# A hybrid decoder step on one core: the order of the first loads, and where the old caches are copied

## The chip, the cores and the metric

The kernel runs on one core of one Trainium2 chip. The metric is the device time of one execution in microseconds (us); smaller is better. The five engines are called here as the profile calls them: PE (TensorE, matmuls; PEld its weight loads), ACT (ScalarE), DVE (VectorE), POOL (GpSimd) and SP (SyncE, which here only issues DMAs). SPq, ACTq and POOLq are their instruction queues; an engine runs its own instructions strictly in program order and waits for others on semaphores.

## What is computed

One layer of a decoder for 576 tokens (512 of a prompt, 64 of samples), width 2048, all in 32 bits. Cut to what matters for this change:

```
h = RMSNorm(x) * ln1
q_a, k_a, v_a, q_r, k_r, v_r, g_r, gate_a, gate_r = split(h @ w_in)
... window attention (the samples with the old caches cache_k, cache_v), retention, gates, w_o ...
x = x + PEER(RMSNorm(x) * ln2)       # product-key experts
x = x + sigmoid(RMSNorm(x) * ln_ple @ w_ple_gate) * (p @ w_ple_proj)
y = RMSNorm(x) * ln_final
new caches of the samples = last 128 rows of [old cache, new keys or values]
```

So 120 of the 128 rows of each old cache are copied unchanged to the outputs `kc` and `vc`, from memory to memory.

## The kernel before, in words

All tensors lie feature-major: `x` is 16 slices k of 128 features by 576 tokens. Every product keeps nearly full precision by splitting each operand in a high part (`h_hi`, `w_hi`, rounded by ACT) and a low part (`h_lo`, `w_lo`, the rest, by DVE), and summing three matmuls: high by high, low by high, high by low. The weights come in blocks of 512 KB (128 by 1024), two for each output tile of 128 features: block 2t holds the slices 0 to 7, block 2t+1 the slices 8 to 15. There are two buffers for raw blocks and two for their parts, so block b uses slot b mod 2. Blocks are loaded by SP (lines 325 to 349): the first two at once (line 348), each later one when DVE has made the low part of the block two before it (semaphore `s_lo`). ACT's split(b) (lines 627 to 632) waits for the load and, from block 2 on, for PE to have used the block two before (`s_used`); DVE's split(b) (lines 1027 to 1031) follows it.

The first norm is not waited for. At the beginning PE multiplies x times the norm's weights alone, and the first five tiles are multiplied by the token's factor when they leave PSUM. ACT makes the high parts (`unscaled`, line 636), DVE the low parts (`unscaled_low`, line 1054), slice by slice as the x tiles land. ACT's program begins with split(0), split(1), the wait for the norm's weights (line 671), then the 16 slices with a wait for each pair's x tile (line 674) and split(2) behind the tenth slice; then 16 squares for the sum of squares, with split(3), split(4) and split(5) among them. DVE's program begins in the same way (lines 1088 to 1099). PE begins with tile 0 (lines 1876 to 1881): for each slot it waits for the block's low part, for each slice for `h_done`. A matmul with the matrix `ones` sums the squares over the partitions (`summed_squares`, line 1848), within tile 2.

POOL issues at the beginning, one behind the other (lines 410 to 422): `ones`, the four norms' weights `lns`, the eight x tiles of 576 KB (two slices each), seven small tables, the copies of the old caches (lines 418 and 419; 960 KB each), two more tables. Then it waits for the end of the first norm (line 424), and issues the rotary tables, a mask and the first keys and values of the old caches for the attention (lines 425 to 443). Between, ACT issues the relaying of the expert rows (`relay`, lines 664 to 667), which runs beside the first stage of the layer.

What orders the work around the change is the program order of each engine, written out by hand, and the semaphores; there is no planner.

Of the kernel before, what the change touches and what calls it, by code (L numbers as in the profile page):

```python
# [29 lines left out]
NP_TOK, NB_S, NS_S = 512, 8, 8  # L30
# [116 lines left out]
def at_step(base, loops, scale=1):  # L147

    v = base
    for reg, per in loops:  # L150
        v = reg * (per * scale) + v
    return v
# [6 lines left out]
def build(nc, d, o):  # L159
    ctx = ExitStack()  # L160
    with ctx:
# [3 lines left out]
        def at(name, shape, dt, offset):  # L165
            size = 4
            for s in shape[1:]:
                size *= s
            assert offset % 4 == 0 and base + offset + size <= limit, (name, offset, size, limit - base)
            return nc.alloc_sbuf_tensor_at(name, shape, dt, offset=base + offset)  # L170
# [64 lines left out]
        s0 = [at(f"s0_{t}", [P, NB_S, P], F32, offset) for t, offset in enumerate((rK, rS, rS + 4096, rR))]  # L235
# [49 lines left out]
        def v_slot(b):  # L285

            q = b % 4
            return (raw[:, q], whi[:, q], wlo[:, q]) if q < 2 else (raw2[:, q - 2], whi2[:, q - 2], wlo2[:, q - 2])
# [14 lines left out]
        def ring_b(t):  # L303
            return PS[:, 4 + 2 * (t % 2):6 + 2 * (t % 2), 0:TH]


        names = """raw0 raw1 hi lo used free_a free_b vt const ones x0 x1 x2 x3 x4 x5 x6 x7 x_again s0 s0_out gn0 gn1 gab0 gab1 gin0 gin1
            p p_done spill0 spill1 gput0 gput1 out win_out kv_out sp_out chain passed passed_pe passed_act
            hk ms rt hf hhi h_done rope tr_k tr_v trf_k trf_v
            as_mm as_m as_e as_p as_t as_tc as_o as_of bs_mm bs_m bs_e bs_p bs_t bs_tc bs_o bs_of  # L310
# [6 lines left out]
        S = {n: ctx.enter_context(nc.semaphore("s_" + n)) for n in names}  # L317
# [5 lines left out]
        @block.sync  # L323
        def _(sp):
            def loads(b0, b1, skip=0):

                with sp.Fori(0, (b1 - b0) // 2) as i:
                    for u in range(2):
                        sp.wait_ge(s_lo, i * 2 + (b0 + u - 1))
                        sp.dma_start(raw[:, u].rearrange("p m c -> p (m c)"), d["w"][i * 2 + (b0 + u + skip)]  # L330
                                     ).then_inc(s_raw[u], 16)

            def value_load(b, loops=()):

                bl = [(r, 8 * n) for r, n in loops]
                sp.dma_start(v_slot(b)[0].rearrange("p m c -> p (m c)"), d["w"][at_step(W_V + b, bl)]
                             ).then_inc(S[f"v_raw{b % 4}"], 16)

            def gated_inputs(g, u, loops=()):

                sp.dma_start(gl[:, u], d["asp"][bass.ds(at_step(GRP * g, [(r, GRP * n) for r, n in loops]), GRP), :, 0:TD]
                             .rearrange("c p t -> p c t")).then_inc(S[f"gl{u}"], 16)
                sp.dma_start(g_in[:, u].rearrange("p b i t -> p b (i t)"),
                             d["g_scr"][0:ND, :, bass.ds(at_step(GRP * g, [(r, GRP * n) for r, n in loops]), GRP)]
                             .rearrange("b j i t -> j b (i t)")).then_inc(S[f"gin{u}"], 16)

            for u in range(2):
                sp.dma_start(raw[:, u].rearrange("p m c -> p (m c)"), d["w"][u]).then_inc(s_raw[u], 16)
            loads(2, B_PG - 16)

            sp.wait_ge(S["g_ev"], 8 * ND + 2)
            for u in range(2):
                sp.wait_ge(S[f"gput{u}"], 16 * ((ND + 1 - u) // 2))
                sp.wait_ge(S[f"asp{u}"], 16 * 4)
            for g in range(2):
                gated_inputs(g, g)
            loads(B_PG - 16, B_PG)


            for b in range(2):  # L360
                sp.wait_ge(s_lo, B_PG + b - 1)
                value_load(b)
            sp.wait_ge(s_used, B_PG)
            for b in range(2, 4):
                value_load(b)
            for u in range(2):
                sp.wait_ge(S[f"asp{u}"], 16 * (PRE // 2))

            def values(g, loops=(), more=True):

                bl = [(r, 8 * n) for r, n in loops]
                for j in range(8):
                    if more and j == 2:

                        sp.wait_ge(S["gat"], at_step(GRP * (g + 1), [(r, GRP * n) for r, n in loops]))
                        gated_inputs(g + 2, g % 2, loops)
                    b = 8 * g + j + 4
                    sp.wait_ge(S["v_lo"], at_step(b - 3, bl))
                    value_load(b, loops)

            with sp.Fori(0, (NG - 2) // 2) as i:
                for g in range(2):
                    values(g, [(i, 2)])
            values(NG - 2, more=False)
            for b in range(NV - 4, NV):
                sp.wait_ge(S["v_lo"], b - 3)
                value_load(b)

            for u in range(2):
                sp.wait_ge(S["v_lo"], NV - 3 + u)  # L390
                sp.dma_start(raw[:, u].rearrange("p m c -> p (m c)"), d["w"][B_PG + SKIP + u]).then_inc(s_raw[u], 16)
            loads(B_PG + 2, N_BLOCKS, SKIP)

            for n in range(KD // 2):
                sp.wait_ge(S["yd"], 2 * n + 2)
                sp.dma_start(o["y"][:, 2 * n:2 * n + 2], x[:, 2 * n:2 * n + 2]).then_inc(S["out"], 16)

            sp.wait_ge(S["out"], 16 * (KD // 2))
            sp.wait_ge(S["win_out"], 32)
            sp.wait_ge(S["kv_out"], 32)  # L400
            sp.wait_ge(S["sp_out"], 16)
            for u in range(2):
                sp.wait_ge(S[f"spill{u}"], 16 * (N_SPILL // 2))
                sp.wait_ge(S["s0_out"], 64)
# [2 lines left out]
        @block.gpsimd  # L407
        def _(pool):
            const, out = S["const"], S["win_out"]
            pool.dma_start(ones[:], d["ones"]).then_inc(S["ones"], 16)  # L410
            pool.dma_start(lns[:], d["lns"]).then_inc(S["ones"], 16)
            for q in range(8):
                pool.dma_start(x[:, 2 * q:2 * q + 2], d["xT"][:, 2 * q:2 * q + 2]).then_inc(S[f"x{q}"], 16)
            for dst, name in ((ident, "ident"), (iota, "iota"), (ln_ret, "ln_ret"), (sink_q, "sink_q"),
                              (sink_r, "sink_r"), (sub_k, "sub_k"), (cdec, "cdec")):
                pool.dma_start(dst[:], d[name]).then_inc(const, 16)

            pool.dma_start(o["kc"], d["cache_k"][:, NS_S:]).then_inc(out, 16)
            pool.dma_start(o["vc"], d["cache_v"][:, NS_S:]).then_inc(out, 16)

            for dst, name in ((mask_p, "mask_p"), (kdec, "kdec")):
                pool.dma_start(dst[:], d[name]).then_inc(S["tabf"], 16)
# [1 line left out]
            pool.wait_ge(S["h_done"], 2 * KD)  # L424
            for dst, name in ((cos_t, "cos"), (sin_t, "sin")):
                pool.dma_start(dst[:], d[name]).then_inc(S["tabr"], 16)

            def keys(b):

                if b >= 2:  # L430
                    pool.wait_ge(S["bs_mm"], b - 1)
                pool.dma_start(ck[:, b % 2], d["ckT"][:, b]).then_inc(S[f"ck{b % 2}"], 16)
# [193 lines left out]
        def _(act):  # L626
            def split(b, loops=()):

                act.wait_ge(s_raw[b % 2], at_step(16 * (b // 2 + 1), loops, 8))
                if b >= 2:  # L630
                    act.wait_ge(s_used, at_step(b - 1, loops))
                nc.scalar.activation(whi[:, b % 2], raw[:, b % 2], ACT.Copy).then_inc(s_hi, 1)  # L632
# [35 lines left out]

            split(0)
            split(1)  # L670
            act.wait_ge(S["ones"], 32)
            for k in range(KD):
                if k % 2 == 0:
                    act.wait_ge(S[f"x{k // 2}"], 16)
# [348 lines left out]
        def _(dve):  # L1023
# [3 lines left out]
            def split(b, loops=()):  # L1027

                dve.wait_ge(s_hi, at_step(b + 1, loops))
                v.tensor_tensor(wlo[:, b % 2], raw[:, b % 2], whi[:, b % 2].bitcast(F32), ALU.subtract  # L1030
                                ).then_inc(s_lo, 1)
# [55 lines left out]

            split(0)
            split(1)
            dve.wait_ge(S["ones"], 32)  # L1090
            for k in range(KD):
                unscaled_low(0, k)
                if k == 9:
# [714 lines left out]
        def _(pe):  # L1808
# [37 lines left out]
                        ins.then_inc(s_used if k == 7 else S["hk"], 1)  # L1846

            def summed_squares(r, b0):
                pe.wait_ge(S["ssq"], (KD - 1) * (r + 1))
                for a in range(2):  # L1850
                    ins = mm(PS[:, b0 + a, 0:TH], ones[:], ss[:, a * TH:(a + 1) * TH], start=True, stop=True)
                ins.then_inc(S["summed"], 1)

            pe.wait_ge(S["ones"], 32)

            def over(src, b0):

# [25 lines left out]
            pe.wait_ge(s_lo, 5)  # L1883
            tile(ring_f(2), None, (0, 0, 8), h_hi, h_lo, range(2), True, False)
            summed_squares(0, 6)
            tile(ring_f(2), None, (0, 0, 8), h_hi, h_lo, range(2, 8), False, False, at=2).then_inc(s_used, 1)
            pe.wait_ge(s_lo, 6)
# [585 lines left out]
```

## Time and profile before

| what | us |
|---|---|
| three runs | 4847.06, 4847.15, 4849.28 |
| their median | 4847.15 |
| the profiled execution | 4847.5 |
| its span, first to last instruction | 4845.9 |
| PE busy in the span | 4784.8 (99%) |
| PE's first matmul starts at | 9.54 |

The profile is of one execution. Times in it count from the start of its span. A row of a timeline gives start, duration, engine, line of the kernel, operation, tiles and the count, and in brackets how long the engine had been idle and what ended that. A row of the chain gives start, duration and what ran. A row of the waits gives who waited for whom, then the total, the number of waits and the longest. A DMA row gives the tiles, the issuing queue, the count, the size of one and the median time from issue to landing. In the table of queues q1 is SP's, q10 is ACT's and q0 is POOL's; a share of 100% is all 16 DMA engines of the core for the whole stretch.

### The profile page before, as it was taken

How to read it: one execution, taken by the hardware profiler on the slowest of the kernel's cores; microseconds unless marked ns; L12 is line 12 of the kernel's file. 1: busy time of each engine (PE TensorE's matmuls, PEld its weight loads, DVE VectorE, ACT ScalarE, POOL GpSimd, SP SyncE). 2: the span in 40 equal slices, each digit the busy share in tenths (PEclk: the TensorE clock that was granted, in tenths of full speed). 3: DMA queues.
4: the chain of work that ended last, by engine and by line, in shares of the span. 5: the costliest groups of instructions: out<-in, count | busy, mean ns of one | idle time of the engine just before them, and what ended most of it. 6: DMA issues, size and time to landing. Idle time of an engine off the chain costs nothing.

```text
span 4845.9 us, 85039 instructions
## 1 busy us (share of the span) xinstructions
PE 4784.8 (99%) x33385; PEld 4703.6 (97%) x33385; DVE 2698.6 (56%) x5056; ACT 1245.0 (26%) x1633; POOL 1225.5 (25%) x896
## 2 busy tenths in 40 slices
PE   8999999999999999999999999999999999999997
PEld 8999999989999999999999999999999999999997
DVE  6644442234426799366666300000799999999844
ACT  4113332132222122211111122222222222222332
POOL 1000000010000034434334444444433333333310
PEclk9999999999999999999999999999999999999999
DMA  6553345445544543355555543333888888888522
GB/s 212 165 165 106 122 155 167 140 153 177 187 125 136 150 131 119 112 171 170 182 180 169 175 145 105 108 105 131 315 302 312 307 303 313 308 303 312 174 82 91
DMA packets 505927, 882.43 MB, mean 182 GB/s; under 512 B 34064, under 2 KB 365856, under 8 KB 483488
## 3 DMA queue, kind: packets, MB, share of 16 engines
q1 hardware_dynamic: 184128, 468.24, 29.3%
q0 software_dynamic: 51328, 278.08, 15.3%
q10 hardware_dynamic: 270336, 134.25, 9.9%
q8 instruction: 92, 1.51, 0.1%
q14 instruction: 43, 0.35, 0.0%
HBM read 796.17 MB, written 220.46 MB: 210 GB/s over the span
## 4 chain that ended last, share of the span: by engine, by line
PE 94%; DVE 2%; DMA 1%; issue 1%; ACT 1%; POOL 0%; ACTq 0%; DVEq 0%; SPq 0%; POOLq 0%
PE PS L1821 67%; PE PS L2301 23%; PE PS L2274 1%; DMA v_raw<-in_w 0%; DVE w_lo L1030 0%; PE PS L2218 0%; PE PS L1929 0%; PE PS L1955 0%; DMA w_raw<-in_w 0%; ACT w_hi L632 0%; DVE h_lo L1054 0%; PE PS L1943 0%; PE PS L2062 0%; DVE ss L1060 0%; DVE rot_s L1108 0%
## 5 line engine op out<-in xcount | busy, mean ns | idle before, releaser
L1821 PE MATMUL PS<-h_hi,w_hi 128*128 128x288 f32 x7808 | 2329.0, 298 | 20.8 <-DVE h_lo L1054 11.0
L1821 PE MATMUL PS<-h_hi,w_lo 128*128 128x288 f32 x7808 | 2307.8, 296 | 0.0
L1821 PE MATMUL PS<-h_lo,w_hi 128*128 128x288 f32 x7808 | 2307.7, 296 | 0.0
L1821 PEld LDWEIGHTS PS<-h_hi,w_hi 128*128 128x128 f32 x7808 | 1471.8, 189 | 51.8 <-issue 34.9
L1821 PEld LDWEIGHTS PS<-h_lo,w_hi 128*128 128x128 f32 x7808 | 1473.0, 189 | 0.6
L1821 PEld LDWEIGHTS PS<-h_hi,w_lo 128*128 128x128 f32 x7808 | 1473.4, 189 | 0.0
L632 ACT ACTIVATE w_hi<-w_raw 128x1024 fp32r<-128x1024 f32 x522 | 553.2, 1060 | 2428.7 <-PE PS L1821 2411.0
L541 POOL TENSOR_TENSOR w_lo<-w_raw,w_hi 128x1024 fp32r<-128x1024 f32 x254 | 623.7, 2456 | 1411.8 <-ACT w_hi L632 1411.8
L1030 DVE TENSOR_TENSOR w_lo<-w_raw,w_hi 128x1024 fp32r<-128x1024 f32 x270 | 333.9, 1237 | 514.6 <-ACT w_hi L632 511.0
L1649 DVE TENSOR_TENSOR af<-gl,g_in 128x416 f32<-128x416 f32 x128 | 76.9, 601 | 550.2 <-DMA g_in<-gate_scr 550.2
L2301 PE MATMUL PS<-a_hi,w_hi 128*128 128x416 f32 x1024 | 359.6, 351 | 3.1 <-DVE a_lo L1657 3.1
L2301 PE MATMUL PS<-a_hi,w_lo 128*128 128x416 f32 x1024 | 362.1, 354 | 0.0
L2301 PE MATMUL PS<-a_hi,v_lo 128*128 128x416 f32 x1024 | 361.5, 353 | 0.0
L2301 PE MATMUL PS<-a_hi,v_hi 128*128 128x416 f32 x1024 | 358.8, 350 | 1.5 <-DVE v_lo L1664 1.5
L2301 PE MATMUL PS<-a_lo,w_hi 128*128 128x416 f32 x1024 | 358.1, 350 | 0.0
L2301 PE MATMUL PS<-a_lo,v_hi 128*128 128x416 f32 x1024 | 357.4, 349 | 0.0
L1701 DVE TENSOR_TENSOR x<-x,PS 128x416 f32<-128x416 f32 x512 | 284.1, 581 | 104.3 <-PE PS L2301 101.6
L587 POOL DMA_INDIRECT rows<-v_rows,row_i x160 | 159.0, 993 | 691.7 <-DVE acc L1682 494.6
L1682 DVE SCALAR_TENSOR_TENSOR acc<-rows,a_sel,acc 128x2048 f32<-128x2048 f32 x128 | 300.2, 2345 | 1.0 <-DMA rows<-v_rows,row_i 0.9
L1593 DVE TENSOR_REDUCE g_st<-PS 128x512 f32<-128x1024 f32 x104 | 127.6, 1227 | 252.9 <-PE PS L2274 251.4
L579 POOL DMA_INDIRECT a_el<-act_scr,act_i x160 | 237.1, 1482 | 50.4 <-issue 48.7
L930 ACT ACTIVATE a_hi<-af 128x416 fp32r<-128x416 f32 x128 | 70.7, 552 | 663.9 <-DVE af L1649 663.9
(310 smaller groups left out, 5194.4 us busy)
## 6 DMA issues: line engine op xcount, KB each, us to landing
w_raw<-in_w SPq DMA_DIRECT2D x652, 512.0 KB, 4.0
v_rows<-in_w ACTq DMA_DIRECT2D x512, 256.0 KB, 3.8
v_raw<-in_w SPq DMA_DIRECT2D x128, 512.0 KB, 7.7
act_scr<-gsp POOLq DMA_DIRECT2D x128, 288.0 KB, 3.7
gate_scr<-g_st POOLq DMA_DIRECT2D x13, 2048.0 KB, 8.9
gl<-act_scr SPq DMA_DIRECT2D x32, 832.0 KB, 5.7
g_in<-gate_scr SPq DMA_DIRECT2D x32, 832.0 KB, 10.4
spill_scr<-spill POOLq DMA_DIRECT2D x40, 288.0 KB, 4.8
```

Source lines behind the costliest of these rows:

```text
L541: nc.gpsimd.tensor_tensor(wlo[:, b % 2], raw[:, b % 2], whi[:, b % 2].bitcast(F32), ALU.subtract).then_inc(s_lo, 1)
L579: pool.indirect_dma_start(a_el[:, n:n + 1], None, act_flat, bass.IndirectOffsetOnAxis(ap=act_i[:, n // GR_X, n % GR_X].unsqueeze(1), axis= ...
L587: pool.indirect_dma_start(rows[:, n % GR_X], None, v_rows, bass.IndirectOffsetOnAxis(ap=row_i[:, n // GR_X, n % GR_X].unsqueeze(1), axis=0 ...
L632: nc.scalar.activation(whi[:, b % 2], raw[:, b % 2], ACT.Copy).then_inc(s_hi, 1)
L930: nc.scalar.activation(a_hi[:, c // GRP % 2, c % GRP], af[:, c % 2], ACT.Copy).then_inc(S["ahi"], 1)
L1030: v.tensor_tensor(wlo[:, b % 2], raw[:, b % 2], whi[:, b % 2].bitcast(F32), ALU.subtract).then_inc(s_lo, 1)
L1593: v.tensor_reduce(g_st[:, u, :, 4 * n:4 * n + 4].rearrange("p i q -> p q i"), both, axis=AX.X, op=ALU.add).then_inc(S["g_ev"], 1)
L1649: v.tensor_tensor(af[:, c % 2].rearrange("p (b t) -> p b t", b=ND), gl[:, par, k].rearrange("p (b t) -> p b t", b=ND), g_in[:, par, :, k], ...
L1682: v.scalar_tensor_tensor(dst[:], rows[:, i], a_sel[:, bass.ds(at_step(n, kl), 1)], dst[:], ALU.mult, ALU.add).then_inc(S["axpy"], 1)
L1701: v.tensor_tensor(xt, xt, PS[:, (2 * j + m) % 8, 0:TD], ALU.add).then_inc(S["v_free"], 1)
L1821: ins = mm(dst[:, a], w[:, m, at + n], xx[:, k, a * TH:(a + 1) * TH], start=first and n == 0 and r == 0, stop=last and n == len(ks) - 1 an ...
L2301: ins = mm(PS[:, f % 8, 0:TD], w[:, m, k], xx[:, par, k], start=k + r == 0, stop=k == GRP - 1 and r == 2)
```

## The change

The norm's weights are issued first on POOL and get a semaphore of their own, which ACT and DVE wait for; `ones` is issued behind the x tiles, and PE waits for it where it is used. SP issues the second weight block when the first x tile has landed. The copies of the old caches are issued behind the first norm and the rotary tables.

```diff
@@ -304,7 +304,7 @@
             return PS[:, 4 + 2 * (t % 2):6 + 2 * (t % 2), 0:TH]
 
 
-        names = """raw0 raw1 hi lo used free_a free_b vt const ones x0 x1 x2 x3 x4 x5 x6 x7 x_again s0 s0_out gn0 gn1 gab0 gab1 gin0 gin1
+        names = """raw0 raw1 hi lo used free_a free_b vt const ones weights x0 x1 x2 x3 x4 x5 x6 x7 x_again s0 s0_out gn0 gn1 gab0 gab1 gin0 gin1
             p p_done spill0 spill1 gput0 gput1 out win_out kv_out sp_out chain passed passed_pe passed_act
             hk ms rt hf hhi h_done rope tr_k tr_v trf_k trf_v
             as_mm as_m as_e as_p as_t as_tc as_o as_of bs_mm bs_m bs_e bs_p bs_t bs_tc bs_o bs_of
@@ -345,6 +345,8 @@
                              .rearrange("b j i t -> j b (i t)")).then_inc(S[f"gin{u}"], 16)
 
             for u in range(2):
+                if u:
+                    sp.wait_ge(S["x0"], 16)
                 sp.dma_start(raw[:, u].rearrange("p m c -> p (m c)"), d["w"][u]).then_inc(s_raw[u], 16)
             loads(2, B_PG - 16)
 
@@ -407,23 +409,22 @@
         @block.gpsimd
         def _(pool):
             const, out = S["const"], S["win_out"]
-            pool.dma_start(ones[:], d["ones"]).then_inc(S["ones"], 16)
-            pool.dma_start(lns[:], d["lns"]).then_inc(S["ones"], 16)
+            pool.dma_start(lns[:], d["lns"]).then_inc(S["weights"], 16)
             for q in range(8):
                 pool.dma_start(x[:, 2 * q:2 * q + 2], d["xT"][:, 2 * q:2 * q + 2]).then_inc(S[f"x{q}"], 16)
+            pool.dma_start(ones[:], d["ones"]).then_inc(S["ones"], 16)
             for dst, name in ((ident, "ident"), (iota, "iota"), (ln_ret, "ln_ret"), (sink_q, "sink_q"),
                               (sink_r, "sink_r"), (sub_k, "sub_k"), (cdec, "cdec")):
                 pool.dma_start(dst[:], d[name]).then_inc(const, 16)
 
-            pool.dma_start(o["kc"], d["cache_k"][:, NS_S:]).then_inc(out, 16)
-            pool.dma_start(o["vc"], d["cache_v"][:, NS_S:]).then_inc(out, 16)
-
             for dst, name in ((mask_p, "mask_p"), (kdec, "kdec")):
                 pool.dma_start(dst[:], d[name]).then_inc(S["tabf"], 16)
 
             pool.wait_ge(S["h_done"], 2 * KD)
             for dst, name in ((cos_t, "cos"), (sin_t, "sin")):
                 pool.dma_start(dst[:], d[name]).then_inc(S["tabr"], 16)
+            pool.dma_start(o["kc"], d["cache_k"][:, NS_S:]).then_inc(out, 16)
+            pool.dma_start(o["vc"], d["cache_v"][:, NS_S:]).then_inc(out, 16)
 
             def keys(b):
 
@@ -668,7 +669,7 @@
 
             split(0)
             split(1)
-            act.wait_ge(S["ones"], 32)
+            act.wait_ge(S["weights"], 16)
             for k in range(KD):
                 if k % 2 == 0:
                     act.wait_ge(S[f"x{k // 2}"], 16)
@@ -1087,7 +1088,7 @@
 
             split(0)
             split(1)
-            dve.wait_ge(S["ones"], 32)
+            dve.wait_ge(S["weights"], 16)
             for k in range(KD):
                 unscaled_low(0, k)
                 if k == 9:
@@ -1846,12 +1847,11 @@
                         ins.then_inc(s_used if k == 7 else S["hk"], 1)
 
             def summed_squares(r, b0):
+                pe.wait_ge(S["ones"], 16)
                 pe.wait_ge(S["ssq"], (KD - 1) * (r + 1))
                 for a in range(2):
                     ins = mm(PS[:, b0 + a, 0:TH], ones[:], ss[:, a * TH:(a + 1) * TH], start=True, stop=True)
                 ins.then_inc(S["summed"], 1)
-
-            pe.wait_ge(S["ones"], 32)
 
             def over(src, b0):
 
```

## Rows read from the trace of the kernel before

**Rows 1.** The page, part 4: the chain that ended last, by engine.

```profile
PE 94%; DVE 2%; DMA 1%; issue 1%; ACT 1%; POOL 0%; ACTq 0%; DVEq 0%; SPq 0%; POOLq 0%
```

**Rows 2.** Waits in 0 to 80 us.

```profile
PE PS L1821 <- DVE h_lo L1054: 11.0, 2, 9.5
```

**Rows 3.** The chain in order of time, 0 to 60 us.

```profile
2.78 4.82 DMA x<-in_xT
...
7.69 0.78 ACT h_hi L636
...
8.58 0.83 DVE h_lo L1054
9.54 8.08 PE PS L1821 x48
...
18.80 1.23 DVE w_lo L1030
...
20.81 5.08 PE PS L1821 x36
...
41.54 1.24 PE PS L1851 x4
```

**Rows 4.** Timeline of 0 to 62 us: the first issues and block 1's split.

```profile
1.52 0.72 POOL L410 DMA_DIRECT2D ones<-in_ones  x1 [0.81 <-POOLq L2446]
2.23 0.58 POOL L411 DMA_DIRECT2D lns<-in_lns  x1
...
5.80 1.06 ACT L632 ACTIVATE w_hi<-w_raw 128x1024 fp32r<-128x1024 f32 x1 [0.40 <-DMA w_raw<-in_w]
```

**Rows 5.** DMA issues: x; weights at 6.84, 8.29, 20.20, 29.70; cos_t; out_kc.

```profile
L413 POOL DMA_DIRECT2D x<-in_xT x8: 557/562/570, 2.8 to 6.4; - x8
...
DMA to landing us min/median/max: 4.8/9.8/14.0
...
w_raw<-in_w SPq DMA_DIRECT2D x1, 512.0 KB, 7.1
...
w_raw<-in_w SPq DMA_DIRECT2D x1, 512.0 KB, 8.4
...
w_raw<-in_w SPq DMA_DIRECT2D x1, 512.0 KB, 7.9
...
w_raw<-in_w SPq DMA_DIRECT2D x1, 512.0 KB, 3.2
...
cos_t<-in_cos POOLq DMA_DIRECT2D x1, 288.0 KB, 3.0
...
out_kc<-in_cache_k POOLq DMA_DIRECT2D x1, 960.0 KB, 15.5
```

**Rows 6.** Queues: SP in 9.9:10.4 and 10.9:11.9, all in 24:25, SP in 25:26.

```profile
q1 hardware_dynamic: 2, 0.01, 4.0%
...
q1 hardware_dynamic: 50, 0.20, 49.7%
...
DMA packets 0, 0.00 MB, mean 0 GB/s; under 512 B 0, under 2 KB 0, under 8 KB 0
...
q1 hardware_dynamic: 55, 0.23, 55.0%
```

**Rows 7.** ACT, POOL and DVE timelines from 32 us; waits of POOL.

```profile
32.54 1.04 ACT L632 ACTIVATE w_hi<-w_raw 128x1024 fp32r<-128x1024 f32 x1
...
96.26 0.54 POOL L426 DMA_DIRECT2D cos_t<-in_cos  x1 [83.25 <-DVE h_lo L1077]
...
99.84 1.23 DVE L1030 TENSOR_TENSOR w_lo<-w_raw,w_hi 128x1024 fp32r<-128x1024 f32 x1 [0.39 <-ACT w_hi L632]
...
105.11 1.06 ACT L632 ACTIVATE w_hi<-w_raw 128x1024 fp32r<-128x1024 f32 x1 [5.30 <-PE PS L1821]
111.47 1.06 ACT L632 ACTIVATE w_hi<-w_raw 128x1024 fp32r<-128x1024 f32 x1 [5.30 <-PE PS L1821]
...
POOL out_k_new L446 <- DVE feat L1111: 91.7, 1, 91.7
```

## The prediction

> **What bounds the kernel now.** I read the page first, then only the first 60 us, since all but one of the edits lie there. The chain that ended last is 94% TensorE (PE) [rows 1]: once PE has begun, work runs from matmul to matmul to the end, and whatever moves PE's first matmul moves the end with it, unless a later wait takes it back. The table of waits of the first 80 us says where PE stood: two waits on the scaled tile h_lo, 11.0 us together, the longest 9.5 [rows 2]. The 9.5 us is the start itself. The other, 1.4 us, lies at 20.8.
>
> The chain of the start, in order of time [rows 3], tells what made PE wait 9.54 us: the first x tile is issued at 2.78 and lands 4.82 us later, ScalarE (ACT) scales its first slice at 7.69, VectorE (DVE) takes the low part at 8.58, the first matmul starts at 9.54. So from the landing of x0 to PE there are 1.94 us, and x0's landing seems to be what is paid for. That is the lure of this change. The timeline of the same stretch shows a second chain that runs just ahead of it [rows 4]: weight block 1, issued before x, is there just ahead of 5.80, where ACT splits it for 1.06 us, and only behind that, in ACT's program order, may it scale x. In the code (lines 669 to 675) split(1) stands ahead of the scaling loop, on DVE too (1088 to 1092), and the diff leaves that order alone.
>
> **The change part by part.** *The norm's weights go first, ones behind the x tiles.* The first issue on POOL takes 0.72 us, the next starts at 2.23 [rows 4]: lns takes the first place, x0 is issued at 2.23 in place of 2.78. Where it lands no row shows. Bounds: 3.0 us after issue, which is what a table of half its size took [rows 5], is 5.2; 4.8 us as now is 7.0. Between them: the table's 3.0 us plus its missing 288 KB at the 0.4 MB per us of a full queue (0.20 MB in 49.7% of 1 us) [rows 6], 0.7 us, gives 5.95, nearest to the case (a quiet queue with block 0 ahead). I take 5.95, 1.65 us earlier than now. The matrix of ones is issued at about 6.5 and lands with the last x tile, issued at 6.4 and 14.0 us on its way, at about 20.5 [rows 5]; its first reader is the sum over partitions at 41.54 [rows 3], so it costs nothing with 20 us of cover. The tables behind it move by one issue, 0.5 us, with the same cover. PE's first wait on ones is removed: it was over long before 9.54, so nothing.
>
> *Block 1 behind x0.* SP now waits for x0's landing and then issues block 1: 5.95 + 0.1 = 6.05. Queued behind that wait on SP are the loads of blocks 2 and 3, wanted only after PE's eighth slice; ACT's split(1) waits for the block, and behind it stand all sixteen scalings, hence PE. How long does the load take? The nearest row is almost the same event: a load of 512 KB on the same queue, issued at 6.84 with the same x tiles in flight, landed in 7.1 us; the next one, issued behind it, took 8.4; an undisturbed one, issued at 29.7, took 3.2 [rows 5]. The table of queues says why: for 3 us the SP queue got next to nothing, 4% in 9.9 to 10.4, and only then did the two share, some 50% each [rows 6]. I take 7.1: block 1 lands at 13.15. Bounds: 3.2 (9.25) and 8.4 (14.45).
>
> From there, with the durations of now: an estimated 0.05 to ACT's start, 1.06 split, 0.03, DVE's 1.23, and the low part of slice 0, 0.83 less 0.08 of overlap, then 0.13 to PE (8.58 + 0.83 to 9.54) [rows 3, 4]: 3.25 us in all, since ACT's scaling (0.78) runs beside DVE's split. First matmul at 13.15 + 3.25 = 16.4, against 9.54: **+6.9 us**. Bounds, with both unknowns at their ends: 5.2 + 0.1 + 3.2 + 3.25 = 11.75, or +2.2; 7.0 + 0.1 + 8.4 + 3.25 = 18.75, or +9.2.
>
> *Is it given back?* All x tiles but the last few are there by then, but PE's two later pauses do not hang on x. The 1.4 us before 20.81 hang on split(2) (18.80 is its low half [rows 3]), which waits until PE has used block 0: it moves with PE. The sum of squares ending at 41.5 is a row of DVE additions, paced by ACT's squares behind that same split and by split(3), which waits for PE's tile 0: it moves too. No gain, no loss.
>
> *The caches' copies.* Leaving 10 to 28 us, they take away a crowd: the load issued at 20.20 beside them took 7.9 us [rows 5]. Nobody waited: ACT comes to that block at 32.54 with no idle time before it [rows 7]. So nothing gained. At their new place, behind the tables at 96.26 [rows 7] (about 104 in the new run), they pass in front of five small POOL loads that the attention over the old caches needs, hundreds of us later (POOL itself next waits 91.7 us for rotary work [rows 7]), and they meet weight loads. A block there is asked for when its slot's low part is done, at 101.1; ACT waits for PE until 111.47 anyway, and PE reaches a split block 4.0 us after its low part (101.07 to 105.1) [rows 7]. So a load may take 10.3 us at no cost and 14.3 before PE waits. Beside the copies one took 7.9: cost nothing. Bounds: zero below (nothing there to gain, PE has no wait), and 1.2 us above, if a load took the copies' own 15.5 [rows 5].
>
> **Sum.** The profiled execution took 4847.5 us (span 4845.9, 1.6 around it); +6.9 makes it 4854.4. It lies 0.35 above the median of the three runs, so against the median I say 4854.0, 0.14% slower: inside 0.2%, 9.7 us, about what a measurement of this kernel can tell from no change.
>
> **The rivals.** *Block 1 shares from its start.* If the engines alternated between the two queues as soon as the load is issued, it would take the undisturbed 3.2 us plus its own transfer once more at half rate (0.52 MB at 0.4 MB per us, 1.3 us), 4.5: landing 10.55, PE at 13.8, +4.3, 4851.5. For it: the even shares after 10.4; against it: the 3 us before [rows 6]. The Trainium skill, "DMA: Bandwidth & Descriptors", section "Queues, rings and completion order", states this as the rule: each engine goes round the queues that have work, packet by packet. The trace agrees from 10.4 on and not in the 3 us before.
>
> *Block 1 waits for the whole backlog* (the other side). The load at 20.20 moved nothing until the copies were through and began in 25 to 26 [rows 6]. If that is the manner, block 1 begins behind the last x tile. That one, now at 20.5, loses 1.5 us of bytes ahead of it (block 1 and ones, 0.59 MB) and 2.6 us of blocks 2 and 3 (1.05 MB, which would wait as well), so lands near 16.4; block 1 follows 1.3 us later at 17.7, PE at 20.9, +11.4, 4858.5: slower by 0.23%. It decides from a landing at 16.0 on. Against it: the load of 6.84 was served amid the x tiles.
>
> *The copies collide with the loads at 104*: another 1.2 us for each of two loads, 4856.4. Against it: 7.9 against 14.3 above.
>
> *The change brings what its order suggests*: x0 earlier by 1.65, PE too, 4845.5. It would need ACT to scale ahead of split(1), which its order forbids; even block 1 unhindered is +2.2. And 9.7 us less would put the first matmul ahead of time zero.
>
> **How the numbers follow.** Forecast (7.1) 0.58; sharing from the start 0.24; the whole backlog 0.10; copies colliding 0.05; the earlier start 0.03. The range takes the bounds of the forecast: at the low end +2.2, 4849.4, which holds the sharing rival too; at the high end +9.2 and 1.2 for one collision, 4857.5; outside it lie the backlog and the earlier start. Slower by over 0.2%: the backlog, and 0.03 for the upper bound with collisions; faster: 0.01; the rest is the same, 0.86.
>
> **What would show it.** Right: ACT's second split of weights at about 13.2 in place of 5.80, its idle time ended by the load; DVE's second low part at 14.3; the first matmul at 16.4, later ones shifted by the same amount; PE's idle 1.4 us before the eleventh slice unchanged; the copies issued by POOL behind the sine table, and no new wait of PE there. Wrong: a load of block 1 that lands before 11 or after 16, a first matmul ahead of 12, a pause at 20.8 or 41.5 that has gone, or PE waiting for split weights around 110.

## The result, and the profile after

The changed kernel is slower: 4852.01 us against 4843.98, medians of 22 runs each, 8.0 us; the ratio is 1.0015 (7.3 us) with a 95% interval of [1.0009, 1.0021], that is 4.4 to 10.2 us. The forecast was +6.9 us, that is slower by less than 0.2%. The runs of one kernel spread over 8 to 13 us (4836.7 to 4849.28 before), more than the three first runs showed, so single profiles are compared below by events of their traces, not by their spans. The profiled execution took 4852.79 us (span 4851.2).

The waits of 0 to 90 us of the kernel after, who for whom, total, count, longest; the PE row answers to [rows 2]:

```profile
PE PS L1822 <- DVE h_lo L1055: 19.9, 2, 18.3
...
ACT w_hi L633 <- DMA w_raw<-in_w: 11.7, 2, 9.8
```

PE's start is at 18.3 in place of 9.5, and one new wait stands beside it: ACT, 9.8 us for a weight load. The chain of 0 to 70 us after, in order of time, answers to [rows 3]:

```profile
2.23 5.28 DMA x<-in_xT
...
7.53 7.53 DMA w_raw<-in_w
...
15.08 1.06 ACT w_hi L633
...
16.17 0.69 DVE w_lo L1031
...
17.31 0.82 DVE h_lo L1055
...
18.27 8.87 PE PS L1822 x48
...
28.31 1.23 DVE w_lo L1031
...
30.32 5.08 PE PS L1822 x36
...
51.15 1.21 PE PS L1853 x4
```

In place of one landing, two stand in a row: x0, and behind it block 1, which takes 7.53 us; then its split, and only then the path of before. The ACT timeline shows the same from the engine that stands:

```profile
15.08 1.06 ACT L633 ACTIVATE w_hi<-w_raw 128x1024 fp32r<-128x1024 f32 x1 [9.77 <-DMA w_raw<-in_w]
16.04 6.76 ACT L637 ACTIVATE h_hi<-x,lns 128x576 fp32r<-128x576 f32 x10
```

When ACT gets to x, it scales ten slices, five tiles, without a pause. They had waited for a weight block that PE uses only from the ninth slice on.

**Where the difference goes then.** The same events, before and after: first matmul 9.54 to 18.27, +8.73; the sum over partitions 41.54 [rows 3] to 51.15, +9.61; ACT's split at 105.11 [rows 7] to 113.12, +8.01, and there it stays for the next 20 us (117.83 to 125.84). So in these two profiles 0.9 us were added within the first tiles, and 1.6 taken back around 90 us. Both turn out to be scatter.

The 0.9 is mostly the pace of the first matmuls. TensorE issues them 0.24 us apart, which is 288 columns at 1.2 GHz, and later ones 0.13 apart, near the pace of 2.4 GHz. PE timeline before, where the one passes into the other, and the same place after:

```profile
12.32 0.44 PE L1821 MATMUL PS<-h_hi,w_lo 128*128 128x288 f32 x1
12.56 0.39 PE L1821 MATMUL PS<-h_hi,w_hi 128*128 128x288 f32 x1
12.79 0.29 PE L1821 MATMUL PS<-h_lo,w_hi 128*128 128x288 f32 x1
12.92 0.29 PE L1821 MATMUL PS<-h_hi,w_lo 128*128 128x288 f32 x1
```

```profile
22.96 0.44 PE L1822 MATMUL PS<-h_lo,w_hi 128*128 128x288 f32 x1
23.20 0.33 PE L1822 MATMUL PS<-h_hi,w_lo 128*128 128x288 f32 x1
23.37 0.29 PE L1822 MATMUL PS<-h_hi,w_hi 128*128 128x288 f32 x1
23.50 0.29 PE L1822 MATMUL PS<-h_lo,w_hi 128*128 128x288 f32 x1
```

Before, 13 matmuls go at the slow pace, after, 20: seven times 0.11, 0.8 us, which is the 8.87 against 8.08 of the two chains. (The granted clock reads 1.00 in either stretch; that it is the clock is read from the spacing alone.) It is no effect of the change. In the twelve traces between 11 and 25 matmuls go at the slow pace, and not by how late PE begins: 14 in experiment 1, which has the same late start, and 25 in experiment 4, which has the early one. Their first 48 matmuls, from the chains of experiments 1 and 4:

```profile
18.41 8.21 PE PS L1823 x48
...
9.98 9.37 PE PS L1820 x48
```

The 1.6 taken back has its largest part in one wait of PE, near 90 us, before and after:

```profile
90.48 0.40 PE L1821 MATMUL PS<-h_hi,w_hi 128*128 128x288 f32 x1 [4.36 <-DVE w_lo L1030]
```

```profile
98.59 0.61 PE L1822 MATMUL PS<-h_hi,w_hi 128*128 128x288 f32 x1 [3.20 <-DVE w_lo L1031]
```

In the nine runs below that leave the relays as they are this wait has any length from 3.2 to 4.8, with the change's edits and without them, so it is scatter and no effect of the change. What is left as the change's own is the later start.

**The queues at the start.** Shares by stretch after, 9.9:10.9 and 10.9:11.9 and 11.9:12.9, POOL's queue q0 and SP's q1, which answer to [rows 6]:

```profile
q0 software_dynamic: 106, 0.42, 103.5%
...
q0 software_dynamic: 71, 0.30, 75.6%
q1 hardware_dynamic: 25, 0.10, 25.9%
...
q1 hardware_dynamic: 56, 0.23, 56.6%
q0 software_dynamic: 51, 0.18, 44.1%
```

Block 1 was issued at 7.53 and moved nothing until some time past 10.9; from there on the two queues share. Of these 3.4 us and more about 1 us is not due to the x tiles: in experiment 6 below, where POOL's queue is almost done, the load's first packets come in 7.7 to 7.8, for an issue at 6.76.

### The profile page after: what moved, and what is told of

Same layout as the page of the kernel before. It is cut to its first block, busy times and chain, and to the rows that moved or that the text cites. A ratio compares the mean times of both kernels' runs of the same rounds, so it can differ in the third digit from the quotient of the medians.

```text
span 4851.2 us, 85041 instructions
## 1 busy us (share of the span) xinstructions
PE 4784.4 (99%) x33385; PEld 4704.0 (97%) x33385; DVE 2694.9 (56%) x5056; ACT 1244.2 (26%) x1633; POOL 1228.5 (25%) x896
## 4 chain that ended last, share of the span: by engine, by line
PE 94%; DVE 2%; DMA 1%; issue 1%; ACT 1%; ACTq 0%; POOL 0%; DVEq 0%; POOLq 0%; SPq 0%
PE PS L1822 67%; PE PS L2301 22%; PE PS L2274 1%; DMA v_raw<-in_w 0%; PE PS L2218 0%; PE PS L1929 0%; DVE w_lo L1031 0%; PE PS L1955 0%; DVE h_lo L1055 0%; ACT w_hi L633 0%; ACTq L668 0%; PE PS L2062 0%; PE PS L1943 0%; DVE ss L1061 0%; DVE rot_s L1109 0%
```

## The experiments

**1. The wait alone.** The kernel before, with this and nothing else:

```diff
             for u in range(2):
+                if u:
+                    sp.wait_ge(S["x0"], 16)
                 sp.dma_start(raw[:, u]..., d["w"][u]).then_inc(s_raw[u], 16)
```

> The kernel before with SP's wait for x0 ahead of block 1, and nothing else of the change. Theory (the wait and ACT's program order are the whole cost): first matmul at about 18.3, as in the changed kernel, and the time 0.10% to 0.2% above before, some 5 to 9 us. Rival (the new order on POOL costs, or the copies at their new place): first matmul near 9.5 and no more than 3 us lost.

Measured: 4852.62 us, ratio 1.0014 [1.0005, 1.0023], 11 runs against 33 of before at 4844.37. The ACT and PE timelines:

```profile
15.22 1.06 ACT L634 ACTIVATE w_hi<-w_raw 128x1024 fp32r<-128x1024 f32 x1 [9.77 <-DMA w_raw<-in_w]
18.41 0.58 PE L1823 MATMUL PS<-h_hi,w_hi 128*128 128x288 f32 x1 [18.41 <-DVE h_lo L1056]
```

The same wait of 9.77, the same start, the same loss. The rivals fall: neither POOL's order nor the copies are needed for it.

**2. All but the wait.** The changed kernel with SP's wait taken out again.

> The changed kernel without SP's wait, all its other edits kept. Theory: first matmul at 9.0 to 9.6, x0 no earlier than 7.0, and the time as before within 3 us (0.06%). Rival (copies beside the relays, or the POOL order, cost): still 4 us or more slower than before, with the first matmul at 9.5. Second rival (my step on x0): x0 lands near 6, the first matmul at 8.0.

Measured: 4844.07 us, ratio 0.9999 [0.999, 1.0008]: the loss is gone. The first matmul came at 9.98, outside the stated 9.0 to 9.6, since x0 landed 5.81 us after its issue at 2.23, at 8.04: no earlier than before, though issued 0.55 earlier. The step "x0 lands near 6" is refuted here already. One row of ACT shows the copies at their new place:

```profile
108.83 1.06 ACT L631 ACTIVATE w_hi<-w_raw 128x1024 fp32r<-128x1024 f32 x1 [8.69 <-DMA w_raw<-in_w]
```

ACT stood 8.69 us for a weight load among the copies and the relays. PE has no wait between 95 and 125 us in this run: the cover which the prediction worked out was used up nearly, but it held.

**3. The split of block 1 later.** The changed kernel, wait and all, with ACT's and DVE's split(1) behind the eighth slice:

```diff
             split(0)
-            split(1)
             act.wait_ge(S["weights"], 16)
             for k in range(KD):
...
                 unscaled(0, k)
+                if k == 7:
+                    split(1)
                 if k == 9:
                     split(2)
```

(and the same on DVE with `unscaled_low`).

> The changed kernel with split(1) moved behind the eighth slice on ACT and DVE, the wait kept. Theory (it is ACT's order that turns the late block into a late start): first matmul at x0's landing of 7.5 plus 1.9, about 9.4; block 1 still lands at 15; then a pause of 0.5 to 1.5 us ahead of the ninth slice, and the time within 3 us of before. Rival (the late block costs the same wherever its split stands): the pause ahead of the ninth slice takes 6 us or more and the time stays 5 to 9 us above before.

Measured: 4841.89 us, ratio 0.9993 [0.9984, 1.0002]. PE and ACT timelines:

```profile
8.81 0.58 PE L1824 MATMUL PS<-h_hi,w_hi 128*128 128x288 f32 x1 [8.81 <-DVE h_lo L1056]
17.33 0.37 PE L1824 MATMUL PS<-h_hi,w_hi 128*128 128x288 f32 x1 [0.30 <-DVE h_lo L1056]
20.22 0.40 PE L1824 MATMUL PS<-h_hi,w_hi 128*128 128x288 f32 x1 [1.06 <-DVE h_lo L1056]
...
14.13 1.06 ACT L633 ACTIVATE w_hi<-w_raw 128x1024 fp32r<-128x1024 f32 x1 [0.78 <-DMA w_raw<-in_w]
```

Block 1 is as late as in the changed kernel but for a microsecond, and PE starts at 8.81, with 0.30 of pause ahead of the ninth slice. So the late load costs only where its split stands ahead of the slices in the programs of ACT and DVE. (The edit moves both; which of the two matters more it doesn't tell.)

**4. The copies alone.** The kernel before, with the two copies behind the sine table as in the change.

> The kernel before with the old caches' copies at their new place, and nothing else. Theory: first matmul at 9.5, the same x landings up to the fourth tile, no new wait of PE between 95 and 140 us, time as before within 3 us. Rival (copies collide with the relays): PE waits for split weights 2 us or more longer in 95 to 140, time up by 3 us or more.

Measured: 4845.74 us, ratio 1.0002 [0.9993, 1.0011]. The first matmul came at 9.98, 0.44 later than in the profile of before, as x0 took 5.26 us and block 1 landed half a microsecond later, with the same loads issued ahead: that is the scatter of the start. Between 95 and 140 us no new wait of PE. The interval is 3.4 us down to 5.3 us up: moving the copies alone costs nothing that can be measured and brings nothing.

**5. x0 with no tile behind it.** The changed kernel, with POOL waiting for x0 before it issues x1 to x7.

> The changed kernel with POOL holding the tiles x1 to x7 until x0 has landed. What does x0's landing hang on? My step (bytes ahead of it on a quiet queue): x0 lands 3.7 us after its issue, at 5.95, also as block 0 is the only load beside it. Rival (the later x tiles share the engines with x0 and take its place): it lands 1 us or more sooner than the 5.3 and 4.6 of the two runs with the other tiles behind it, so between 3.2 and 3.9. Second rival (a fixed start-up of the queue): 4.6 to 5.3 as there. The rest of the start is later in any case.

One execution (4843.84, which says nothing about a few us). The chain:

```profile
2.23 4.98 DMA x<-in_xT
7.23 3.28 DMA w_raw<-in_w
```

Queues in 4:4.5, 5:5.5 and 6.5:7, POOL's:

```profile
q0 software_dynamic: 13, 0.05, 70.2%
...
q0 software_dynamic: 33, 0.15, 76.6%
...
q0 software_dynamic: 9, 0.02, 11.6%
```

x0 takes its 5 us even so: neither the later tiles nor block 1 hold it here. Block 0's bytes are through at 4.0; from there on x0's own packets are slow: engines 70% busy moved 0.05 MB in half a microsecond, a quarter of what a full queue moves, and single packets came until 6.9. Of the three statements the second rival's number, 4.6 to 5.3, is the one met; that a fixed start-up of the queue is the cause isn't shown by it. And unforeseen: with POOL's tiles x1 to x7 issued only behind it, from 7.50 on, block 1 took 3.28 us in place of 7.53, and the first matmul came at 13.72.

**6. Two tiles first.** The changed kernel, with x2 to x7 held until block 1 has landed.

> The changed kernel with POOL holding x2 to x7 until block 1 has landed. Theory (block 1 stands 3 to 4 us behind x tiles already queued): with only x1 in flight it lands 3.2 to 5 us after its issue, at 11 to 12.5 in place of 15.1, and the first matmul comes at 14.3 to 15.8; PE then waits for x2 and the tiles behind it. Rival (a load asked for at that time takes 7 us whatever is in flight): 7 us or more, the first matmul at 18.

One execution. The chain:

```profile
2.23 4.51 DMA x<-in_xT
6.76 3.52 DMA w_raw<-in_w
```

The load takes 3.52 us in place of 7.53, first matmul at 13.49 (0.8 below the stated span, as x0 landed earlier by that much). With experiment 5 this is what the theory has: it is the x tiles already queued that keep block 1 back.

**7. Waiting for x1.** The changed kernel with SP waiting for `x1` in place of `x0`: a larger dose of the same.

> The changed kernel with SP waiting for the second x tile in place of the first. x1 lands about 1.5 us behind x0. Theory (start = landing waited for + 7.4 + 3.2): the first matmul at 19.8, 1.5 us later than in the changed kernel, and the time some 8 to 11 us above before. Rival (block 1 is served at a fixed place behind the x tiles): the first matmul at 18.3 as before, no dose.

Measured: 4854.33 us, ratio 1.002 [1.0011, 1.003], 10 runs against 21 of before at 4843.43. The chain:

```profile
8.53 7.64 DMA w_raw<-in_w
```

The PE timeline:

```profile
19.38 0.58 PE L1822 MATMUL PS<-h_hi,w_hi 128*128 128x288 f32 x1 [19.38 <-DVE h_lo L1055]
```

SP went on 1.0 us later (x1 was closer behind x0 than the 1.5 I had put), and PE's start is 1.1 us later. The load again takes 7.6: no fixed place behind the tiles, but a delay from its issue. 19.8 was stated; start = landing waited for + 7.6 + 3.2 gives the 19.4 measured.

**8. The relays spread.** The kernel of experiment 3, with the ten relays of the rescaling loop issued two to a half tile in the next loop:

```diff
                 if k in (4, 9):
                     split(10 + k // 8)
-                if k < 10:
-                    relay(k // 2, k % 2)
...
                 split(2 * t + 2)
                 relay(t, 0)
+                if t < 2 * N_H0 + 2:
+                    relay(t - N_H0 - 1, 0)
```

(and the same with `relay(t, 1)`).

> The kernel with split(1) behind the eighth slice, and in it the ten relays of ACT's rescaling loop spread over the next ten half tiles. Theory (PE's wait of 3.2 to 4.4 us near 90 us comes from ACT standing in the issue of these relays): that wait falls under 0.5 us, no new one by 150 us, and the time is 4 to 8 us below before (0.10% to 0.16%). Rival (the wait is DVE's own, or two relays a half tile fill the queues and delay the weights): the wait stays, or new waits of 2 us and more come between 100 and 150, and the time is that of before within 3 us.

Measured: 4843.98 us, ratio 1.0 [0.9991, 1.0009]: nothing won. PE's waits from 75 to 150 us:

```profile
87.86 0.40 PE L1826 MATMUL PS<-h_hi,w_hi 128*128 128x288 f32 x1 [1.24 <-DVE w_lo L1034]
...
108.44 0.37 PE L1826 MATMUL PS<-h_hi,w_hi 128*128 128x288 f32 x1 [0.62 <-DVE w_lo L1034]
...
129.74 0.40 PE L1826 MATMUL PS<-h_hi,w_hi 128*128 128x288 f32 x1 [1.88 <-DVE w_lo L1034]
```

The wait near 90 shrank to 1.24, below the 3.2 to 4.8 of the other traces, so the relays seem to have part in it, but 0.34, 0.62 and 1.88 came after it: 4.1 in all, as in the kernel of experiment 3, which has 3.2 and 1.0. The stated 4 to 8 us were a miss.

**9. x0 by SP.** The kernel of experiment 3, with SP issuing x0 between block 0 and the wait, and POOL beginning with x1 behind lns.

> The kernel with split(1) behind the eighth slice, and x0 issued by SP behind block 0 in place of POOL. Theory (x0's five us are the start of POOL's queue, not bytes): x0 lands 4.0 to 4.6 us after its issue at 1.4, so at 5.4 to 6.0, the first matmul at 7.4 to 8.0; the pauses of later slices take some of it back; time 1 to 4 us below before. Rival (x0's time is the bytes of block 0 and x0 on the engines): x0 lands at 7 as on POOL, the first matmul near 9.

Measured: 4842.53 us, ratio 0.9998 [0.9989, 1.0007]. The DMA issues in 1.3 to 1.5:

```profile
x<-in_xT SPq DMA_DIRECT2D x1, 576.0 KB, 4.9
```

The chain:

```profile
1.52 5.01 DMA lns<-in_lns
```

Queues in 2:5, where POOL's moved nothing:

```profile
q1 hardware_dynamic: 252, 1.02, 97.6%
```

x0 took 4.9 us on SP's queue too, and landed at 6.3 because it was issued 0.8 earlier; now the 32 KB of lns, 5.01 us on its way, were the last to come, and the first matmul was at 8.41, between the two statements. But these 4.9 us are another matter than those of experiment 5: SP's queue moved 1.02 MB in 3 us, a full queue's rate; that is block 0's 0.52, which went ahead, and most of x0's 0.59. Here x0 takes long for the bytes ahead of it, which is the rival's mechanism though not its landing at 7, and lns waits for both. Whether POOL's slow first packets come from POOL's queue, this run can't tell.

**10. Experiment 3 again.**

> The kernel with split(1) behind the eighth slice once more, for a narrower interval. Theory (the start is back, and the time is that of before or up to 2.5 us less): ratio between 0.9993 and 1.0003. Rival (the first figure, 2.5 us less, was scatter on the side of a loss): above 1.0003.

Measured: 4844.27 us against 4844.45, ratio 0.9998 [0.9989, 1.0007]; first matmul at 9.00, the sum over partitions at 41.62 (41.54 before). The 2.5 us of the first time don't come again. With its start 0.5 us earlier, this version is the kernel before, within what can be measured; none of the versions tried is measurably faster.

## Why the prediction was right, step by step

*The start is the path, and split(1) stands on it.* Right: experiments 1 and 2 put the whole loss on SP's wait, experiment 3 shows that the loss goes with the place of split(1) in the order of ACT and DVE.

*x0 lands at 5.95.* Wrong, and the largest miss: 7.51, beyond its stated upper bound of 7.0. The step took a table's 3.0 us and added the rest of the bytes at the rate of a full queue. In the eleven traces in which POOL issues x0 it took 4.5 to 5.8 us from its issue, whether block 1, the other tiles or neither were beside it; the value of before, 4.8, which I had used as the upper bound only, came near. That it did was partly luck, for the time is made up in another way. Before, blocks 0 and 1 have the engines until about 5, and POOL's bytes then move at nearly the full rate at once; after, block 0 is through by 4, and POOL's queue is slow for a microsecond more. POOL's queue in 4.5:5 and 5:5.5 before, then in 4:4.5 and 4.5:5 after:

```profile
q0 software_dynamic: 4, 0.02, 8.0%
...
q0 software_dynamic: 76, 0.17, 94.0%
```

```profile
q0 software_dynamic: 13, 0.06, 68.5%
...
q0 software_dynamic: 22, 0.09, 67.2%
```

So block 1 did stand in x0's way before, and x0 gained little when it was gone. The Trainium skill, "DMA: Bandwidth & Descriptors", section "Anatomy of one DMA — SWDGE (gpsimd) path", gives 2.0 us and the bytes at 436 GB/s, an estimated 3.4 for this tile; no trace here agrees, the shortest is 4.5. By it the step would have been further off, at an estimated 5.6.

*The load takes 7.1 us beside the x tiles.* Right: 7.53, and 7.39 and 7.64 in experiments 1 and 7. Its cause as given, the tiles that are already in the queues, is shown by experiments 5 and 6, one execution each: 3.3 with the tiles issued behind it, 3.5 with one tile ahead.

*3.25 us from the landing to PE.* Right: 15.06 to 18.27, 3.21.

*Nothing is given back.* Right for the two pauses (1.42 and 1.36 before, 1.60 and 1.45 after). Not foreseen was the scatter of two things: the number of matmuls at the slow pace, +0.8, and the wait near 90 us, -1.2 in these two profiles.

*The copies cost nothing at either place.* Right as far as experiment 4 can tell, though with less room than stated; a load there held ACT for 8.7 us in experiment 2, and for 9.7 in experiment 8, where the relays were denser.

*The sum.* +6.9 stated; +8.73 at the first matmul and 8.0 between the medians, within the bounds (+2.2 to +9.2) and the interval (4.4 to 10.2). The start kept within its bounds although x0 did not, since the load stayed 0.9 under its upper bound of 8.4. The absolute figure, 4854.0, stood on three runs whose median lay 3.2 us above that of the 22; that it came within 2 us of the 4852.01 is in part luck, as the change was put 1.1 us too small.

*The rivals.* Sharing from the start fell: the load moved nothing for over 3 us, about 1 of which it takes on quiet queues too. By the rule of the Trainium skill, "DMA: Bandwidth & Descriptors", "Queues, rings and completion order", that an engine goes round the queues with work, packet by packet, the start would have been +4.3; the trace agrees with it from 11 us on and not in the 3 us before. That the whole backlog goes first fell as well: from 11.9 on both queues were served, and x tiles still came. That x0's earlier issue brings an earlier start fell twice, by ACT's order and by x0's landing.

## What to carry to other kernels

A load that is moved back delays everything that stands behind it in its consumer's program: look there, not at the place where the data is used. When a load moves, its place in its consumer's order has to move with it, as in experiment 3. And take a load's duration from a row with the same queues filled, best of all from a transfer of the same size at the same place: 3.3 and 7.5 us were the same 512 KB.

## What the runs showed of the hardware that was not expected

The first x tile of 576 KB takes 4.5 to 5.8 us from its issue by POOL in eleven traces, in two ways. With blocks 0 and 1 both ahead on SP's queue it gets next to nothing until about 5 (0.02 MB in 4.5:5 before). With block 1 held back, its queue is slow at first: 0.04 to 0.08 MB in 4:4.5 in eight traces, where later half microseconds move 0.2. Why these packets are slow stays open.

A load on SP's queue that is issued while some six tiles of POOL's queue are under way moves nothing for over 3 us and then gets half of the engines; with one tile under way, or with the tiles issued only behind it, it lands in 3.3 to 3.5. Which part of the queues holds it back no run here tells.

The matmuls at the start go 0.24 us apart for 11 to 25 matmuls and then 0.13, while the granted clock reads 1.00 throughout. A difference of up to 1.5 us in TensorE's first tile (14 slow matmuls more, at 0.11) is then no sign of a change in the kernel.
